# Laying out an attention stage by an estimate of the VectorE and ScalarE queues

**Profile.** The page is one execution under the profiler, slowest core; times in us unless marked ns, Lnnn a source line. Parts: engine busy times, 40 slices in busy tenths (PEclk is TensorE's granted clock), DMA queues, the critical chain, the costliest instruction groups (busy, mean ns, idle before and its releaser), DMA issues.

```text
span 1135.3 us, 19722 instructions; the slowest of 8 cores (1133.5 to 1135.3 us)
## 1 busy us (share of the span) xinstructions
PE 1085.4 (96%) x6896; PEld 591.1 (52%) x6896; DVE 524.7 (46%) x819; ACT 471.5 (42%) x892; POOL 99.4 (9%) x181
## 2 busy tenths in 40 slices
PE   3999999999999999999999999999999999999995
PEld 2857565557765795444444444444444444444442
DVE  4754758765477675343437776212211121222221
ACT  5544477656566567322225878211111111211111
POOL 6620000000000000002000000211111000000000
PEclk9999999999999999999999999999999999999998
DMA  9851201120133205616005641744554210333321
GB/s 236 199 90 22 44 11 20 29 38 11 20 57 43 34 3 92 114 18 94 1 1 187 205 147 57 102 75 76 78 81 73 38 20 1 112 113 110 111 94 56
DMA packets 31920, 82.67 MB, mean 73 GB/s; under 512 B 4016, under 2 KB 4272, under 8 KB 31696
## 3 DMA queue, kind: packets, MB, share of 16 engines
q0 software_dynamic: 18768, 36.31, 21.5%
q1 hardware_dynamic: 13056, 45.10, 12.3%
HBM read 100.93 MB, written 16.78 MB: 104 GB/s over the span
## 4 chain that ended last, share of the span: by engine, by line
PE 81%; ACT 7%; DVE 5%; issue 4%; DMA 2%; ACTq 0%; SPq 0%; DVEq 0%; POOL 0%; POOLq 0%
PE ps L173 67%; PE ps L170 13%; ACT arena L184 6%; DVE arena L187 2%; DMA arena<-x 2%; DVE arena L190 2%; DVE arena L201 1%; ACT arena L255 1%; PE ps L176 0%; DVE ps L187 0%; DVE arena L197 0%; ACTq L68 0%; SPq L210 0%; DVEq L68 0%; ACT L255 0%
## 5 line engine op out<-in xcount | busy, mean ns | idle before, releaser
L173 PE MATMUL ps<-arena 128*128 128x512 bf16 (+2 forms) x4304 | 926.1, 368 | 8.3 <-ACT arena L184 6.8
L173 PEld LDWEIGHTS ps<-arena 128*128 128x128 bf16 x4304 | 412.9, 98 | 471.9 <-issue 16.3
L184 ACT ACTIVATE arena<-ps 128x512 bf16<-128x512 f32 (+5 forms) x578 | 353.0, 619 | 607.4 <-PE ps L173 501.3
L187 DVE TENSOR_TENSOR arena<-ps,arena 128x512 bf16<-128x512 f32 (+3 forms) x332 | 223.8, 677 | 430.2 <-PE ps L173 326.6
L170 PE MATMUL ps<-arena 128*128 128x256 bf16 (+5 forms) x2336 | 223.3, 239 | 7.8 <-DVE arena L201 2.8
L170 PEld LDWEIGHTS ps<-arena 128*128 128x128 bf16 x2336 | 167.8, 105 | 31.3 <-issue 14.2
L187 DVE TENSOR_TENSOR arena<-arena 128x512 bf16<-128x512 bf16 (+2 forms) x208 | 108.5, 524 | 69.8 <-ACT arena L184 60.8
L184 ACT ACTIVATE arena<-arena 128x1 f32<-128x1 f32 (+4 forms) x155 | 84.8, 551 | 34.6 <-DMA arena<-x 13.6
L187 DVE TENSOR_TENSOR ps<-ps,arena 128x512 f32<-128x512 f32 x96 | 67.2, 700 | 10.3 <-DVE arena L187 0.5
L190 DVE SCALAR_TENSOR_TENSOR arena<-arena 128x1024 bf16<-128x1024 f32 (+2 forms) x49 | 63.0, 1288 | 18.3 <-ACT arena L184 14.3
L176 PE MATMUL ps<-arena 128*128 128x128 bf16 x256 | 21.7, 234 | 20.6 <-DVE arena L190 19.7
(11 more groups left out here) (26 smaller groups left out, 97.8 us busy)
## 6 DMA issues: line engine op xcount, KB each, us to landing
arena<-x SPq DMA_DIRECT2D x32, 512.0 KB, 5.5
y<-arena SPq DMA_DIRECT2D x31, 512.0 KB, 2.9
arena<-y SPq DMA_DIRECT2D x16, 512.0 KB, 4.2
arena<-w_qk POOLq DMA_DIRECT2D x24, 256.0 KB, 4.1
arena<-w_fg POOLq DMA_DIRECT2D x22, 256.0 KB, 4.4
arena<-w_fu POOLq DMA_DIRECT2D x22, 256.0 KB, 6.0
arena<-w_fd POOLq DMA_DIRECT2D x11, 512.0 KB, 8.0
arena<-w_gt POOLq DMA_DIRECT2D x16, 256.0 KB, 4.3
```

The source lines that it names most:

```text
L173: tk.op("pe", lambda e: e.matmul(out, lhsT=lhsT, rhs=rhs, start=start, stop=stop), reads, writes, mark)
L184: tk.op("act", lambda e: e.activation(out=out, in_=in_, func=func, **kw), reads, writes)
L187: tk.op(eng, lambda e: e.tensor_tensor(out=out, in0=in0, in1=in1, op=op), reads, writes)
```

**Starting point.**

| what | value |
|---|---|
| time of the profiled execution | 1136.9 us |
| its span (slowest core) | 1135.3 us |
| spans of the 8 cores | 1133.5 to 1135.3 us |
| mean granted TensorE clock | 0.994 to 0.996 |
| TensorE busy | 1085.4 us, 96% of the span |
| VectorE busy | 524.7 us, 46% |
| ScalarE busy | 471.5 us, 42% |
| share of the last-ending chain on TensorE | 81% |

**Computes.**

```
h = RMSNorm(x);  u_pool, q, k, v, g_pool, g_attn = split(h @ w_in)      # 512 | 1536 | 1536 | 1536 | 1024 | 1024
y_pool = (per-group linear of centred means of u_pool, minus itself) * scale @ w_pool_br
q, k = rotary(q), rotary(k)                      # q*cos + rotate_half(q)*sin
for each of 3 head groups (8 heads of 64), dilations 1, 4, 16:
    softmax over 64 dilated steps each side + self  -> output, log denominator
o = group outputs of a head slot, weighted by their denominators;  y_attn = o @ w_attn_br
mix = (sigmoid(g_pool)*y_pool + sigmoid(g_attn)*y_attn) @ w_out;  x = x + RMSNorm(mix)
x = x + RMSNorm((silu(h2 @ w_gate) * (h2 @ w_up)) @ w_down),  h2 = RMSNorm(x)
```

**Patch.** Two estimates, `est["act"]` and `est["dve"]`, follow when ScalarE and VectorE will have emptied their queues, in units of one matmul (0.2155 us). `charge` adds an operation to one of them and gives the time of its end, and `free_at`, the time at which a mask, a rotation or a division product is emitted, and the choice of the engine for a pair of key evictions come from it, in place of the fixed lags and holds. A rotation becomes due one matmul time behind the estimated end of its cosine product. `stall` moves the reckoned present (`now`) forward where TensorE is expected to wait. The groups of a head at which accumulation is held back (`HOLD`) go from 2, 1 to 3, 2, 1 steps. The denominators have four halves of the two buffers instead of two. The diff, cut:

```diff
@@ -393,45 +393,64 @@
 
             held = []
 
-            def later(lag, fn, tag=None):
-                held.append((clock[0] + lag, fn, tag))
+            def later(at, fn, tag=None):
+                held.append((at, fn, tag))
                 held.sort(key=lambda h_: h_[0])
 
             def flush_held(upto):
                 while held and held[0][0] <= upto:
                     held.pop(0)[1]()
 
-            def flush_R(lag=0.0):
-                flush_held(clock[0])
-                while pendR and pendR[0][5] + lag <= clock[0]:
-                    k, q_, outs, res, _, _ = pendR.pop(0)
+            UNIT = 0.2155
+            skew = [0.0]
+            est = {"act": 0.0, "dve": 0.0}
+
+            def now():
+                return clock[0] + skew[0]
+
+            def charge(eng, us, dep=None):
+                start = max(est[eng], now() + 1.5 if dep is None else dep)
+                est[eng] = start + us / UNIT
+                return est[eng] + 0.4
+
+            def stall(until):
+                skew[0] += max(0.0, until - now())
+
+            qk_done = {}
+
+            def flush_R(force=0):
+                flush_held(now())
+                while pendR and (force > 0 or pendR[0][4] <= now()):
+                    force -= 1
+                    stall(pendR[0][4])
+                    k, q_, outs, res, _ = pendR.pop(0)
                     MM(bank(k), rotR, qs[q_], start=False, stop=True, reads=(("qs", q_), "smbf"), writes=(("ps", k),),
                        mark=True, shared=True)
-                    free_at[k] = clock[0] + 6.0
+                    on_dve = len(outs) == 2 and est["dve"] + 2.5 / UNIT < est["act"] + 1.18 / UNIT
                     for n_, (dst, src) in enumerate(outs):
-                        if len(outs) == 2 and res[3] == 2 and made.get(("u", 1), 0):
+                        if on_dve:
                             VCOPY(dst, src, reads=(("ps", k), ("Kz", res[1])), writes=(("QK", res[1], 1 + n_, res[3]),))
+                            free_at[k] = charge("dve", 0.69)
                         else:
                             ACT(dst, src, AF.Copy, reads=(("ps", k), ("Kz", res[1])), writes=(("QK", res[1], res[2] + n_, res[3]),))
+                            free_at[k] = charge("act", 0.59)
+                    qk_done[res[1]] = free_at[k]
 
             free_at = {}
             rotate = [True]
 
-            def pbank(hold=18.0):
+            def pbank():
                 if rotate[0]:
                     k = pbanks[0][pb_i[0] % len(pbanks[0])]
                     pb_i[0] += 1
                     while any(p_[0] == k for p_ in pendR):
-                        clock[0] = max(clock[0], pendR[0][5])
-                        flush_R()
+                        flush_R(1)
                     return k
+                while all(k in open_bank + [p_[0] for p_ in pendR] for k in pbanks[0]):
+                    flush_R(1)
                 busy_ = open_bank + [p_[0] for p_ in pendR]
-                while all(k in busy_ for k in pbanks[0]):
-                    clock[0] = max(clock[0], pendR[0][5])
-                    flush_R()
-                    busy_ = open_bank + [p_[0] for p_ in pendR]
                 k = min((k for k in pbanks[0] if k not in busy_), key=lambda k: free_at.get(k, 0.0))
-                free_at[k] = clock[0] + hold
+                stall(free_at.get(k, 0.0))
                 return k
 
             open_bank = []
@@ -440,7 +459,7 @@
                 jp, g = units[u]
                 slot = u % 4
                 buf = QT[slot] if m == 0 else KT[slot]
-                k = pbank(8.0 + RLAG + 6.0)
+                k = pbank()
                 open_bank.append(k)
                 s_ = slot * 2 + m
                 for c in range(8):
@@ -466,7 +485,8 @@
                         outs.append((b_[pr, :].rearrange("p (c b a) -> p c b a", c=4, b=4)[:, :, :, tb * 32:(tb + 1) * 32],
                                      bank(k)[pr, :].rearrange("p (a b c) -> p c b a", b=4, c=4)))
                 made[("u", u)] = made.get(("u", u), 0) + 1
-                pendR.append((k, q_, outs, ("QK", slot, m, tb), None, clock[0]))
+                charge("dve", 0.69)
+                pendR.append((k, q_, outs, ("QK", slot, m, tb), charge("dve", 0.70) + 1.0))
                 open_bank.remove(k)
                 if m == 1 and tb == 3:
                     if u + 4 < 12:
@@ -502,7 +522,7 @@
                     writes=(("V", s_, n2),))
                 made[("w", w)] = made.get(("w", w), 0) + 1
                 open_bank.remove(k)
-                free_at[k] = clock[0] + 5.0
+                free_at[k] = charge("act", 0.60)
                 if w + 2 < 6 and n2 == 7:
                     issue_v(w + 2)
                 if w == 5 and n2 == 7:
@@ -516,14 +536,13 @@
             def w_steps(w):
                 return [lambda n2=n2: v_step(w, n2) for n2 in range(8)]
 
-            HOLD = {0: 2, 1: 1}
+            HOLD = {0: 3, 1: 2, 2: 1}
             made = {}
 
             def need(key, i):
                 while made.get(key, 0) < 8:
                     assert run(1.0, lambda: pick(i))
 
-            RLAG = 11.0
             cur = [None]
 
             def run(units_, source):
@@ -539,7 +558,7 @@
                         cur[0] = None
                         continue
                     clock[0] += d_
-                    flush_R(RLAG)
+                    flush_R()
                 return True
 
             def u_step(g, q, mid=lambda: ()):
@@ -562,7 +581,7 @@
                     VCOPY(u2[g % 2][:, i:i + 2, :], bank(k)[:, 0:256].rearrange("p (i f) -> p i f", i=2), reads=(("ps", k),),
                           writes=(("u", g % 2, 2 * q + h_),))
                     open_bank.remove(k)
-                    free_at[k] = clock[0] + 4.0
+                    free_at[k] = charge("dve", 0.42)
                     if h_ == 0:
                         yield from mid()
                         yield 0.25
@@ -602,17 +621,18 @@
                     TT(gT[g % 2][:, tb * 512 + c0:tb * 512 + c0 + 8], bank(k)[:, c0:c0 + 8], icnt[:, g, v, :], ALU.mult,
                        reads=(("ps", k), "C1i"), writes=(("grpE", g % 2, tb),))
                 open_bank.remove(k)
-                free_at[k] = clock[0] + 5.0
+                free_at[k] = charge("act", 0.60)
                 yield 0.1
 
             def grp_step(g, tb):
                 if g == 0 and tb == 0:
                     assert all(j_[1] >= 1000 for j_ in todo)
-                    flush_R(-1000.0)
+                    flush_R(1000)
                     tk.inherit(tuple(("mixT", g_, q_) for g_ in range(4) for q_ in range(4)), tuple(("cs", q_) for q_ in range(4)))
-                k = pbank(5.0)
+                k = pbank()
                 MM(bank(k), wgrp[g], gT[g % 2][:, tb * 512:(tb + 1) * 512],
                    reads=(("grp", g % 2, tb), ("grpE", g % 2, tb), "wgrp"), writes=(("ps", k),), mark=True)
+                free_at[k] = charge("dve", 0.74)
                 TS(mixedT[:, g, tb * 512:(tb + 1) * 512], bank(k), psc[:, g:g + 1], None, ALU.mult,
                    reads=(("ps", k), "psc"), writes=(("mixT", g, tb),))
                 yield 1.0
@@ -697,8 +717,9 @@
                 qk = qk_res(slot)
                 need(("u", jp * 3 + g), i)
                 if any(p_[3] in qk for p_ in pendR):
-                    flush_R(-1000.0)
-                k = pbank(6.0)
+                    flush_R(1000)
+                stall(qk_done.get(slot, 0.0))
+                k = pbank()
                 Qv = QT[slot].rearrange("p (c b a) -> p c b a", c=4, b=4)
                 for m, n in enumerate(tl):
                     o_ = bank(k)[:, m * W:(m + 1) * W]
@@ -719,27 +740,42 @@
                 assert p_ not in live.values()
                 live[i] = p_
                 ACT(PT[p_], bank(k), AF.Exp, reads=(("ps", k),), writes=(("PT", p_),), scale=0.125)
+                free_at[k] = pt_at = charge("act", 0.60)
                 if g == 2:
                     m0 = 2048
                 else:
                     nt = NT if g == 0 else 4
                     m0 = g * 1024 + (0 if tl[0] % nt == 0 else (512 if tl[-1] % nt == nt - 1 else 256))
-                later(4.0, lambda: TT(PT[p_], PT[p_], masks[:, m0:m0 + 512], ALU.mult, reads=(("PT", p_), "C1m"),
-                                       writes=(("PT", p_), ("PTm", i))))
-
+
+                def mask_():
+                    TT(PT[p_], PT[p_], masks[:, m0:m0 + 512], ALU.mult, reads=(("PT", p_), "C1m"),
+                       writes=(("PT", p_), ("PTm", i)))
+                    masked[i] = charge("dve", 0.42, pt_at)
+
+                later(pt_at, mask_)
+
+            masked = {}
             dn_i = [0]
 
             def emit_norm(jp, hh, c):
                 orow = slice(64 * hh, 64 * hh + 64)
                 drow = slice(64 - 64 * hh, 128 - 64 * hh)
-                d_ = dn_i[0] % 2
+                d_ = dn_i[0] % 4
                 dn_i[0] += 1
```

(21 more changed lines are left out.)

**Predicted.** TensorE was taken to bound the kernel where the change acts, with 14 us idle from 85 to 425 us; 5.6 us removed less about 0.5 us given back made 5 us net, so 1133.5 us, range 1127 to 1140 us.

**Effect.** About level: a run takes 0.47% less time than it did.

The changed kernel takes 1132.64 us (median of 4 runs, 1132.02 to 1134.89) against 1138.38 us before (1137.73 to 1140.77): a ratio of 0.9953, 95% interval 0.9941 to 0.9965, so 0.5% faster. Times are medians of all runs, while ratios go by the runs in the fast state alone (in the slow one, the cores of one die show a lower granted clock). TensorE's work is the same: the page after has the same 6896 matmuls and nearly the same busy time, so that the gain lies in its waits.

What follows compares the result with a forecast made beforehand.

Steps and rivals of the forecast that it cites:

- The ceiling: TensorE's idle time in the four stretches from 85 to 425 us, 14.1 us of 340, as the most the change could gain.
- the size: Net gain of 5 us: 5.6 us of TensorE's idle time removed, about 0.5 us given back.
- The share removed: 40 per cent of TensorE's 14 us idle from 85 to 425 us, 5.6 us, taken as removed.
- the term that brought most: Key evictions go to the shorter queue instead of a fixed quarter of them; no size given.
- The stretch that it singled out: 170 to 255 us, said to hold 6 us of TensorE's idle time, where VectorE has its fullest queue (63.7 us).
- its main step: Estimates from the queues make banks or masks asked for too early rarer; bank waits on ScalarE 6.8 us, VectorE copies 2.8 us.
- Rotations: Due about 2.0 us after their projection when VectorE is free, against 2.4 us; coming too early gives back about 0.5 us.
- the prediction's way to the other side: Estimate runs ahead of VectorE; a quarter of 96 rotations stop TensorE some 0.5 us each: 12 us more, less gain, 1145 us.

**Why the time came out as predicted, and the reason only in part.**

**The main cause.** The larger part of the gain is VectorE set free of key evictions. The kernel before with one edit, all key evictions on ScalarE and no estimate of any queue, took 1133.52 us against 1137.36 us, a ratio of 0.9966 (0.9953 to 0.9979); the whole change has 0.9953 (0.9941 to 0.9965). Conversely the change with the old rule for keys, 22 of 96 halves on VectorE, kept only 0.9983 (0.9974 to 0.9992). By either count about two thirds of the gain, 0.34 or 0.30 of 0.47%, hang on which engine evicts keys; with wide intervals, since the first edit together with the deeper holds and the four denominator halves gave 0.9976 (0.9965 to 0.9986), which is half. A pair of halves took VectorE 1.37 us (2 x 686 ns) and ScalarE 1.18 us (2 x 591 ns). More than that, it had to wait in VectorE's queue behind sine and cosine products and masks: in one place of the kernel before, TensorE stood for 1.05 us for a key whose eviction ended 3.48 us after its rotation had begun; on ScalarE the same took 1.74 us. With all keys on ScalarE, TensorE's waits on VectorE fell from 6.4 to 0.6 us, and its waits on ScalarE rose by 3.3 us.

The Trainium skill, "VectorE: DVE Perf Modes", section on the TRN2 errata, gives 120 cycles plus one per element at 0.96 GHz for VectorE and 172 plus one per element at 1.2 GHz for ScalarE from PSUM to SBUF; an estimate from that is 658 and 570 ns for 512 elements. The trace agrees within 5% (686 and 591 ns): for this copy ScalarE is the faster engine by a seventh.

**The ceiling and the size: right, the size partly by luck.** The prediction reckoned 14 us of idle TensorE between 85 and 425 us as all that could be won, and 5 us net. TensorE's idle time there fell by 4.3 us, from 14.1 to 9.8, and the time by 5.7 us between the medians (0.47% by the ratio). The share removed, taken as 40%, measured 30%; what the ratio has above that lies within its interval of 4.0 to 6.7 us. But the prediction gave no reason for 40%, and the term that brought most, the key evictions, had no number there. The stretch that it singled out, 170 to 255 us with 6 us of idle TensorE, gave up only 0.9 us.

**The reason: its main step is not borne out.** The prediction said that due times and bank times computed from the queues would make early requests rarer, and named key evictions in one sentence, as a matter of balance. With the due times put back to fixed lags and the reckoned present no longer moved on at a full bank, the kernel took 1131.62 us, a ratio of 0.9948, no slower than the whole change. With only the choice among free banks put back it took 1131.36 us. So neither the choice of banks nor the pair of estimated due times and moves, taken out with the other left in, is worth a measurable part. Taking both out together, with the keys still on ScalarE, was not tried. Something of the estimates seems to count: keys, holds and denominators without any estimate reached 0.9976 (0.9965 to 0.9986), and the change with the old choice of the bank 0.9948 (0.9933 to 0.9963); over the same number of matmuls in the attention stage the first took 332.5 us, the second 330.2. TensorE's waits for banks that ScalarE holds were 4.5 us in the changed kernel, 6.8 before and 8.1 with keys, holds and denominators alone, so early requests for banks did become rarer. Which estimate brings this 0.2% is open: the choice of banks, the moves, or the engine of each key chosen by the queues, which may stand in for each other.

**Rotations: wrong in sign.** The prediction let rotations, which come sooner, give back 0.5 us. Their waits on the cosine product went from 1.8 us to none in the list of TensorE's waits. Their feared price is real where the parts are torn apart: with bank estimates and moves alone, lags fixed, rotations waited 5.6 us in 9 cases and the kernel took 1140.78 us, slower than before. That was the prediction's way to the other side (1145 us) in kind. That the change avoids it because it reckons its due times with the same present that it moves is argued, not shown.

**Parts that are not settled.** Taking holds and denominators back cost 1.9 us in the changed kernel (1134.50 us), with waits for masks and division products up from 1.8 to 3.5 us; adding them to the kernel before with all keys on ScalarE brought nothing (1134.65 against 1133.52 us). They interact with the rest. Fixed bank times without the moves made the changed kernel slower than before (1139.77 us), though its keys were on ScalarE: the present ran behind, and what was laid out against it came at the wrong time. That this is the way it loses is read from its waits and from the run with fixed lags, not measured by itself. Of that loss 0.7 to 1.0 us is TensorE's clock. All cores stood at one place for a product of VectorE (2.28 us on core 1); six of them ran on at a lower granted clock (0.57 from 236 to 240 us on core 1), and the two that kept 1.00 were that much quicker over the same matmuls.

**What to carry to other kernels.**

When a scheduling change has several parts, put each back alone and add the cheapest alone: here one condition, with no reckoning, brought 0.34 of the 0.47% that a model of two queues was credited with. And take parts out together as well as one by one: two that can stand in for each other both look worthless alone. Look in the trace, at a wait that an operation ends, for what stood ahead of that operation in its queue, and for what the other engine did just before: a copy that could run on either belongs on the one that was idle, above all when the busy one also makes what the bottleneck waits for. A reckoned clock has to move on for all that is laid out against it or for nothing; two halves of the model (bank estimates and moves without due times, 1140.78 us; due times without the moves, 1139.77 us) were worse than none.

**What the runs showed that was not expected.**

A copy of 64 partitions takes as long as one of 128: 591 against 597 ns on ScalarE (512 elements each, PSUM to SBUF), and VectorE's products from PSUM show the same (684 against 690 ns before), so a key evicted in two halves costs two full copies on whichever engine does it. And work moved to an engine that is busy about as long can still pay: from 85 to 425 us VectorE had 222.8 and ScalarE 208.9 us of work before, and with all keys on ScalarE 211.1 and 224.4 us, and still TensorE waited less (busy 327.9 instead of 325.9 of 340 us). Last, a wait can cost more than its length: with fixed bank times in the changed kernel TensorE stood once for 2.28 us, and behind the wait its granted clock fell (to 0.57 from 236 to 240 us on core 1) on six of eight cores; over the same matmuls these took 0.7 to 1.0 us more than the two that kept 1.00 after the same wait.
